# A recurrence layer with one step between its hand-overs, and its input-gate product moved to VectorE

**Profile.** The page is one execution under the profiler, slowest core; times in us unless marked ns, Lnnn a source line. Parts: engine busy times, 40 slices in busy tenths (PEclk is TensorE's granted clock), DMA queues, the critical chain, the costliest instruction groups (busy, mean ns, idle before and its releaser), DMA issues.

```text
span 2365.3 us, 41587 instructions; the slowest of 8 cores (2341.6 to 2365.3 us)
## 1 busy us (share of the span) xinstructions
PE 1697.3 (72%) x13174; PEld 896.1 (38%) x13174; DVE 1185.1 (50%) x2025; ACT 1107.4 (47%) x1647; POOL 456.6 (19%) x740
## 2 busy tenths in 40 slices
PE   3789897796565878888748777695444407799997
PEld 1344443352344555555424443242111103344443
DVE  0677756730545432222223444403578775666558
ACT  0111115532455888888736423434655635522225
POOL 1111105410000000000011332302333424400017
PEclk8889898898788999999979987787766658899998
DMA  9656527663000100000064764130000007412126
GB/s 156 169 159 179 156 49 215 156 136 62 8 15 9 32 9 9 12 12 8 4 149 81 126 143 108 54 84 18 1 1 0 2 17 224 155 37 36 36 90 217
DMA packets 56120, 185.30 MB, mean 78 GB/s; under 512 B 10000, under 2 KB 19552, under 8 KB 47136
## 3 DMA queue, kind: packets, MB, share of 16 engines
q0 software_dynamic: 25024, 97.36, 20.7%
q1 hardware_dynamic: 30880, 85.28, 11.1%
HBM read 203.20 MB, written 40.83 MB: 103 GB/s over the span
## 4 chain that ended last, share of the span: by engine, by line
PE 50%; DVE 15%; ACT 12%; issue 10%; DMA 9%; POOL 3%; DVEq 1%; SPq 0%; ACTq 0%; POOLq 0%
PE pq L550 18%; PE pq L411 6%; PE pq L1183 6%; ACT s_bp_pt L1192 6%; DVE s_c_uc L764 3%; PE pq L733 3%; PE pq L694 3%; PE pq L1251 2%; DMA s_bp_iq<-qc 2%; PE pq L891 2%; DMA s_cPG<-kvpool,s_cidx 2%; PE pq L779 2%; DVE s_bp_stg L1268 1%; PE pq L1072 1%; PE pq L1187 1%
## 5 line engine op out<-in xcount | busy, mean ns | idle before, releaser
L550 PE MATMUL pq<-s_XH,s_ring 128*128 128x512 bf16 (+1 forms) x2560 | 482.2, 347 | 46.0 <-DMA s_ring<-wt 30.1
L1192 ACT ACTIVATE s_bp_pt<-pq 128x1024 bf16<-128x1024 f32 (+1 forms) x480 | 436.1, 958 | 135.5 <-PE pq L1251 75.6
L550 PEld LDWEIGHTS pq<-s_XH,s_ring 128*128 128x128 bf16 x2560 | 218.1, 99 | 298.3 <-issue 75.7
L411 PE MATMUL pq<-s_ring,s_G 128*128 128x512 bf16 (+1 forms) x1088 | 277.9, 415 | 58.2 <-DMA s_ring<-wt 47.2
L1183 PE MATMUL pq<-s_bp_qa,s_bp_ks 128*128 128x512 bf16 (+3 forms) x640 | 181.6, 351 | 26.4 <-ACT s_bp_pt L1192 20.6
L779 PE MATMUL pq<-s_c_ub,s_ring 128*128 128x512 bf16 (+1 forms) x160 | 60.9, 528 | 175.3 <-ACT s_c_ub L774 175.3
L411 PEld LDWEIGHTS pq<-s_ring,s_G 128*128 128x128 bf16 (+1 forms) x1088 | 110.9, 105 | 198.1 <-issue 100.5
L1251 PE MATMUL pq<-s_bp_v,s_bp_pt 128*128 128x65 bf16 x3296 | 181.8, 195 | 0.5 <-ACT s_bp_pt L1192 0.5
L1251 PEld LDWEIGHTS pq<-s_bp_v,s_bp_pt 128*128 128x128 bf16 x3296 | 152.8, 98 | 63.5 <-issue 3.1
L557 ACT ACTIVATE s_a_t<-pq 128x512 f32<-128x512 f32 (+1 forms) x80 | 41.2, 515 | 288.2 <-PE pq L550 171.1
L1262 DVE TENSOR_SCALAR s_bp_sm<-pq 128x12 f32<-128x12 f32 x64 | 10.9, 171 | 282.8 <-PE pq L1251 281.1
(11 more groups left out here) (274 smaller groups left out, 2939.0 us busy)
## 6 DMA issues: line engine op xcount, KB each, us to landing
s_ring<-wt POOLq DMA_DIRECT2D x35, 1024.0 KB, 10.8
xres<-s_R SPq DMA_DIRECT2D x48, 512.0 KB, 3.0
s_R<-xres SPq DMA_DIRECT2D x48, 512.0 KB, 5.9
s_R<-xt SPq DMA_DIRECT2D x16, 512.0 KB, 5.5
yt<-s_R SPq DMA_DIRECT2D x16, 512.0 KB, 3.0
s_XH<-xT POOLq DMA_DIRECT2D x4, 1024.0 KB, 48.7
s_bp_qa<-s_G SPq DMA_DIRECT2D x32, 128.0 KB, 2.4
rowsT<-s_bp_stg SPq DMA_DIRECT2D x12, 256.0 KB, 7.7
```

The source lines that it names most:

```text
L411: fw.op("pe", lambda e: e.matmul(self.psum2[pi][0:n, h * 512:h * 512 + 512], lhsT=self.G[:, k, t0:t0 + n], rhs=w[:, k, :], start=(k == 0), ...
L550: fw.op("pe", lambda e: e.matmul(p_[:, 0:n], lhsT=w[:, k, q * 128:(q + 1) * 128], rhs=self.XH[:, k, t0:t0 + n], start=(k == 0), stop=(k == ...
L1192: fw.op("act", lambda e: e.activation(out=pt[:, 0:ncols], in_=ps_[:, 0:ncols], func=AF.Exp), reads=pbs[0:len(it["banks"])], writes=[ptb])
```

**Timings so far.**

| | before |
|---|---|
| time, median of 3 runs | 2369.77 us (2369.32 to 2421.25) |
| the profiled execution's own time | 2366.35 us |
| its span on the slowest core | 2365.3 us |
| busy over the span: TensorE, VectorE, ScalarE, GpSimd | 72%, 50%, 47%, 19% |
| last matmuls of z run to | 1604.9 us |
| first matmuls of the output projection of layer C on the chain of waits | 1962.7 us |
| VectorE, ScalarE, TensorE, GpSimd busy, 1725 to 1790 us | 48.56, 38.55, 28.05, 24.43 us of 65 |
| granted TensorE clock, 1560 to 1600 and 1725 to 1790 us | 1.00 and 0.66 |

**Reference program.**

```python
u, z = jnp.split(x @ w_in, 2, axis=-1)
uc, new_buf = causal_dwconv(u, buf, conv_w)          # width 4
uc = uc + conv_b
ub = uc.reshape(bsz, t_len, N_RG_BLOCKS, RG_BLOCK)   # 4 blocks of 256 channels
r = jax.nn.sigmoid(jnp.einsum('btni,nij->btnj', ub, w_a).reshape(bsz, t_len, D_RNN) + b_a)
i = jax.nn.sigmoid(jnp.einsum('btni,nij->btnj', ub, w_x).reshape(bsz, t_len, D_RNN) + b_x)
log_a = (-RG_C * jax.nn.softplus(-lam)) * r
a = jnp.exp(log_a)
b = jnp.sqrt(-jnp.expm1(2.0 * log_a)) * (i * uc)
b = b.at[:, 0].add(a[:, 0] * h0)
_, h = lax.associative_scan(combine, (a, b), axis=1)  # h[t] = a[t] * h[t-1] + b[t]
y = (jax.nn.silu(z) * h) @ w_out
...
x = layer_norm(ALPHA * x + y, ln_g[2], ln_b[2])
```

**Modification.**

- The loop has nine stages in place of seven: evacuation and cast become stages of their own (`evac`, `cast`), and each stage takes a unit one step after the stage before it. The projection runs four steps ahead of the gate functions (two before), and the scan four behind (five before). `s_c_uc` gets a third buffer pair.
- The input gate is written into `IU` itself, and the product (gate + 1) x uc is one in-place operation on VectorE, in place of a multiplication and an addition on GpSimd.
- The roots of a block run in two batches, token tiles 0 to 2 in step 3 of the block and tiles 3 and 4 in step 1 of the next.
- Weight tiles lie in the order c_u0, c_u1, c_wax, and the groups let `c_out0` be fetched from the third block on and `c_out1` after the last projection.
- The small constants of the gates are computed ahead of z.

```diff
@@ _weights_layout @@
     add("c_u0", _wtile(wc, np.arange(0, 512)))
+    add("c_u1", _wtile(wc, np.arange(512, 1024)))
     add("c_wax", np.concatenate([blk(inp["c_w_a"][0]), blk(inp["c_w_x"][0])], axis=1))
-    add("c_u1", _wtile(wc, np.arange(512, 1024)))
@@ layer_C @@
-            UC = [[(sb(f"uc{i}{kk}", [128, 512]), Buf()) for kk in range(2)] for i in range(2)]
+            UC = [[(sb(f"uc{i}{kk}", [128, 512]), Buf()) for kk in range(2)] for i in range(3)]
-            TH = [(sb(f"th{kk}", [128, 512]), Buf()) for kk in range(2)]
...
             def proj(i):
-                wu, wub = self.wtile("c_u0" if nb < 2 else "c_u1", group="c_u0")
+                grp = "c_u0" if nb < 2 else "c_u1"
+                wu, wub = self.wtile(grp, group=grp)
...
+            def cast(i):
+                for kk in range(2):
+                    uc, ucb = UC[i % 3][kk]
+                    ub, ubb = UB[i % 2][kk]
+                    fw.op("act", lambda e: e.activation(out=ub[:, 0:n], in_=uc[:, 0:n], func=AF.Identity), reads=[ucb], writes=[ubb])
...
             def gates(i):
-                wax, waxb = self.wtile("c_wax", group="c_u0")
-                for kk in range(2):
-                    uc, ucb = UC[i % 2][kk]
-                    ub, ubb = UB[i % 2][kk]
-                    fw.op("act", lambda e: e.activation(out=ub[:, 0:n], in_=uc[:, 0:n], func=AF.Identity), reads=[ucb], writes=[ubb])
+                wax, waxb = self.wtile("c_wax", group="c_u0" if nb < 2 else "c_u1")
...
             def rest1(i):
-                    fw.op("pool", lambda e: e.tensor_tensor(out=th[:, 0:n], in0=th[:, 0:n], in1=uc[:, 0:n], op=ALU.mult), reads=[thb, ucb], writes=[thb])
-                    fw.op("pool", lambda e: e.tensor_tensor(out=IU[:, kk, t0:t0 + n], in0=th[:, 0:n], in1=uc[:, 0:n], op=ALU.add), reads=[thb, ucb], writes=[iub[(kk, tt)]])
+                    fw.op("dve", lambda e: e.scalar_tensor_tensor(out=iu, in0=iu, scalar=1.0, in1=uc[:, 0:n], op0=ALU.add, op1=ALU.mult), reads=[iub[ka], ucb], writes=[iub[ka]])
...
-            def roots(nb):
-                for tt in range(5):
+            def roots(tts):
+                for tt in tts:
...
-            for i in range(-2, U + 5):
-                if i + 2 < U:
-                    proj(i + 2)
+            for i in range(-4, U + 4):
                 if 0 <= i + 1 < U:
-                    conv0(i + 1)
-                if i - 5 >= 0:
-                    scan(i - 5)
+                    cast(i + 1)
+                if 0 <= i + 2 < U:
+                    conv0(i + 2)
+                if 0 <= i + 3 < U:
+                    evac(i + 3)
+                if i + 4 < U:
+                    proj(i + 4)
+                if i + 4 == U - 1:
+                    self.wtile("c_wax", group="c_wax")
                 if 0 <= i < U:
                     act1(i)
                 if 0 <= i + 1 < U:
-                    conv(i + 1)
+                    gates(i + 1)
+                if i % 5 == 3 and 3 <= i < U:
+                    roots((0, 1, 2))
+                if i % 5 == 1 and 6 <= i:
+                    roots((3, 4))
+                if 0 <= i + 2 < U:
+                    conv(i + 2)
+                if 0 <= i - 4:
+                    scan(i - 4)
                 if 0 <= i < U:
                     rest1(i)
-                if 0 <= i + 1 < U:
-                    gates(i + 1)
-                if 0 <= i < U and i % 5 == 4:
-                    roots(i // 5)
```

More of the change, by code:

```diff
@@ L687, in layer_C @@
             cw = VEC["c_conv"][0]
+            lam = self.vec("c_lam")
+            fw.op("act", lambda e: e.activation(out=cl[:, 0:8], in_=lam, func=AF.Exp, scale=-1.0), reads=[self.b_vecs], writes=[clb])
+            fw.op("dve", lambda e: e.tensor_scalar(out=cl[:, 0:8], in0=cl[:, 0:8], scalar1=1.0, scalar2=None, op0=ALU.add), reads=[clb], writes=[clb])
+            fw.op("act", lambda e: e.activation(out=cl[:, 0:8], in_=cl[:, 0:8], func=AF.Ln), reads=[clb], writes=[clb])
+            fw.op("dve", lambda e: e.tensor_scalar(out=cl[:, 0:8], in0=cl[:, 0:8], scalar1=-4.0, scalar2=None, op0=ALU.mult), reads=[clb], writes=[clb])
+            fw.op("dve", lambda e: e.tensor_scalar(out=cl[:, 8:16], in0=self.vec("c_b_a"), scalar1=0.5, scalar2=None, op0=ALU.mult), reads=[self.b_vecs], writes=[clb])
+            fw.op("dve", lambda e: e.tensor_scalar(out=cl[:, 16:24], in0=self.vec("c_b_x"), scalar1=0.5, scalar2=None, op0=ALU.mult), reads=[self.b_vecs], writes=[clb])
+            fw.op("dve", lambda e: e.memset(cl[:, 24:25], 0.25), writes=[clb])
             for m in range(8):
@@ L697, in layer_C @@
                     fw.op("act", lambda e: e.activation(out=self.G[:, m, t0:t0 + n], in_=pz[:, 0:n], func=AF.Silu), reads=[pzb], writes=[self.gb[(m, tt)]])
[L698 to L705, removed]
             units = [(nb, tt) for nb in range(4) for tt in range(5)]
@@ L730, in proj, with evac @@
                     b_ = 2 * (i % 2) + kk
+                    for k in range(8):
+                        fw.op("pe", lambda e: e.matmul(self.psum[b_][:, 0:n], lhsT=wu[:, k, q * 128:(q + 1) * 128], rhs=self.XH[:, k, t0:t0 + n],
+                                                       start=(k == 0), stop=(k == 7)),
+                              reads=[wub, self.xb[(k, tt)]], writes=[self.psb[b_]])
+            def evac(i):
+                nb, tt = units[i]
+                t0, n = TT[tt]
+                for kk in range(2):
+                    m = 2 * nb + kk
+                    b_ = 2 * (i % 2) + kk
                     pu, pub = self.psum[b_], self.psb[b_]
[L732 to L735, removed]
                     if tt < 4:
@@ L787, in act1 @@
                     a_ = AA[:, kk, t0:t0 + n]
-                    th, thb = TH[kk]
+                    ka = (kk, tt)
                     fw.op("act", lambda e: e.activation(out=a_, in_=self.psum[4 + 2 * kk][:, 0:n], func=AF.Tanh, scale=0.5, bias=cl[:, 8 + m:9 + m]),
[L790 to L794, removed]
+                          reads=[self.psb[4 + 2 * kk], clb], writes=[aab[ka]])
+                    fw.op("act", lambda e: e.activation(out=IU[:, kk, t0:t0 + n], in_=self.psum[5 + 2 * kk][:, 0:n], func=AF.Tanh, scale=0.5, bias=cl[:, 16 + m:17 + m]),
+                          reads=[self.psb[5 + 2 * kk], clb], writes=[iub[ka]])
+                for kk in range(2):
+                    m = 2 * nb + kk
+                    a_ = AA[:, kk, t0:t0 + n]
+                    ka = (kk, tt)
+                    fw.op("act", lambda e: e.activation(out=a_, in_=a_, func=AF.Exp, scale=cl[:, m:m + 1], bias=cl[:, m:m + 1]), reads=[aab[ka], clb], writes=[aab[ka]])
+                    fw.op("act", lambda e: e.activation(out=E2(kk, tt), in_=a_, func=AF.Square), reads=[aab[ka]], writes=[e2b[ka]])
             def rest1(i):
@@ L799, in rest1 @@
                 for kk in range(2):
-                    uc, ucb = UC[i % 2][kk]
-                    th, thb = TH[kk]
-                    fw.op("pool", lambda e: e.tensor_tensor(out=th[:, 0:n], in0=th[:, 0:n], in1=uc[:, 0:n], op=ALU.mult), reads=[thb, ucb], writes=[thb])
-                    fw.op("pool", lambda e: e.tensor_tensor(out=IU[:, kk, t0:t0 + n], in0=th[:, 0:n], in1=uc[:, 0:n], op=ALU.add), reads=[thb, ucb], writes=[iub[(kk, tt)]])
-                    fw.op("dve", lambda e: e.tensor_scalar(out=E2(kk, tt), in0=E2(kk, tt), scalar1=1.0, scalar2=None, op0=ALU.min), reads=[e2b[(kk, tt)]], writes=[e2b[(kk, tt)]])
-            def roots(nb):
-                for tt in range(5):
+                    uc, ucb = UC[i % 3][kk]
+                    ka = (kk, tt)
+                    iu = IU[:, kk, t0:t0 + n]
+                    fw.op("dve", lambda e: e.scalar_tensor_tensor(out=iu, in0=iu, scalar=1.0, in1=uc[:, 0:n], op0=ALU.add, op1=ALU.mult), reads=[iub[ka], ucb], writes=[iub[ka]])
+                    fw.op("dve", lambda e: e.tensor_scalar(out=E2(kk, tt), in0=E2(kk, tt), scalar1=1.0, scalar2=None, op0=ALU.min), reads=[e2b[ka]], writes=[e2b[ka]])
+            def roots(tts):
+                for tt in tts:
                     for kk in range(2):
```

**Forecast.** The prediction took VectorE's own work to set the loop: about 246 us plus 20 for filling and stops, ending 266 us after projections begin. Gains of 75 + 8, about 82 us, gave 2288 us, range 2264 to 2322.

**Effect.** Faster: a run takes 4.1% less time than it did.

The changed kernel took 2267.38 us (median of 4 runs) beside 2369.55 us of the kernel before: 0.9587 of its time, 95% interval 0.9545 to 0.9629. The medians take in one slow execution of each kernel (2329.41 and 2421.25 us), which the ratio leaves out.

The account below looks back on a forecast made before the run.

Parts of the forecast that it names:

- VectorE runs nearly without stops, and its own work sets the loop: Recurrence loop: with a step between all hand-overs, VectorE's work of about 246 us sets the length.
- 75 us of gain: Recurrence loop: scans end near 1871 us on the timeline instead of near 1946.
- 83 + 91 + 28 + 16 = 218 us: VectorE's loop work: 96 taps 83 us, 32 scan groups 91, 32 new products 28, 32 clamps and a gap 16.
- The small units, the filling and the stops: Recurrence loop: four small units estimated at 28 us; filling the pipeline and stops around root batches at 20 us.
- The wait named: Loop before: ScalarE and TensorE wait for VectorE's convolution, as several hand-overs of one unit fall into one step; no size given.
- VectorE is slowed beside GpSimd's products: Convolution taps in the loop: 1.07 us on average beside GpSimd's products, 0.75 us when starting ahead of them.
- Of the 15 us of weight transfer, 8 are won: After the last scan: output weights lie ready, but residual rows are still fetched late, so 8 of 15 us count.
- 75 + 8: Whole kernel: 75 us from the loop plus 8 us from the weight transfer, summed to about 82 us.
- The strongest way to the other side: Loop: scan waits for roots, ScalarE for the scan's buffer; only the weight wait goes, about 2355 us; within 2%: 0.12.
- ScalarE would stay below VectorE's load: Recurrence loop: ScalarE's extra table loads leave it below VectorE's load; no size given.

**Why the prediction was right, and where its terms were off.**

**The main cause** of the 102 us is the order of the recurrence loop, which gave 60 of them. Before, ScalarE's cast, the gate matmuls, the next projection, its evacuation, the first tap of the convolution and the gate functions followed each other in one ring through the in-order queues of ScalarE and TensorE, with VectorE's slow taps beside the gate functions. With only the products moved to VectorE, an ordinary turn still took 15.85 us for 12.3 us of VectorE's work. ScalarE's waits for projection results of full size came to 74.7 us over the loop before, and to 3.4 us after. The new order took 59.8 us from the loop with the products on GpSimd (339.5 to 279.7 us) and 59.9 us with them on VectorE (315.2 to 255.3 us). Of that at most 3.4 us belong to the constants computed earlier: VectorE's first tap came 1613.54 - 1604.91 = 8.6 us after the first projection before, and 1605.08 - 1599.90 = 5.2 us after it now. With the added step at the evacuation alone the loop took 245.9 us, with the added step at the cast alone 257.5, so one cut of the ring is enough.

TensorE's granted clock does not explain the gain of the order: it was 0.66 over the loop before and 0.68 with the new order and the products on GpSimd, where the 59.8 us were already won. Two things came with every kernel of the new order and were not tested by themselves: the third buffer pair of the convolution's result, and gate functions in which the tanh operations of both channel tiles come ahead of the exponentials (a part of the change that the list of changes does not name). Nor did any run add one step to the old order.

**VectorE runs nearly without stops, and its own work sets the loop: right, with more stops than estimated.** VectorE was busy for 69% of the loop before and 79% after, and runs whole steps of 12.34 us without waiting. The loop was forecast to end 266 us after the first projection and ended after 255.3; 75 us of gain were forecast and 84 measured. Two terms were off and partly cancelled. The work of the 16 full units was priced at 83 + 91 + 28 + 16 = 218 us and measured 16 x 12.34 = 197 us: a product and a clamp were priced at 1.36 us together and take 0.94 from start to start, a tap at 0.86 and takes 0.79, while a scan group takes 2.85 us where 2.84 were priced. The small units, the filling and the stops were estimated at 28 + 20 = 48 us and took 255 - 197 = 58. That the loop came within 11 us is in part the luck of these two errors.

**Which wait made the ring: named in part.** The prediction said that ScalarE and TensorE wait for VectorE's convolution because several hand-overs fall into one step. The hand-overs are right. The wait named is the smaller one: ScalarE's casts waited 22.7 us for the taps in the loop before, and its evacuations 74.7 us for the projection.

**VectorE is slowed beside GpSimd's products: right, and moving them is worth 24 us.** Moving the products cut the loop by 24.3 us in the old order and by 24.4 us in the new one. How much of it is the slowing and how much GpSimd's own time for a product was not separated. VectorE's busy time in the old order fell from 234 to 203 us although it does 22 us of products itself: a tap went from 1.04 to 0.75 us on average over the loop, a clamp from 0.81 to 0.42. The Trainium skill's page "SBUF — State Buffer", section "Who interferes with whom", says that a VectorE instruction with two inputs in SBUF contends with a GpSimd instruction that reads SBUF; the taps agree, with the numbers just given.

**Of the 15 us of weight transfer, 8 are won: right in kind, half in size.** The forecast took only the transfer on the chain and let the residual rows take back half of it. The gap between the last scan and the first residual operation was 21.3 us, since the first output projection comes after the transfer, and became 5.3 us: 16 us won. With the weight order and groups of before put back into the changed kernel it was 22.6 us again, and the loop stayed at 255.3, so the weights' place is the cause. (The scans before ended at 1944.4 us, not near 1946, and 75 + 8 is 83, not 82; neither changes a reading.)

**The strongest way to the other side**, a step that lasts as long as before because the scan waits for roots and ScalarE for the scan's buffer, did not come. Putting the roots in one batch and the scan five units behind, as before, left the loop at 255.3 us, so two batches instead of one give nothing. The batches themselves still stop VectorE: 16 us of its waits for the first tap follow them. That ScalarE would stay below VectorE's load held, but narrowly: 192 us busy in the loop, table loads included, against 200.

**What the sum does not hold.** The loop and the gap give 84.2 + 16.0 = 100.2 us. The rest of the kernel took 5 us longer (400.2 to 405.1 us), which no run isolates. The remaining 7 us of the 102 lie ahead of the loop, where the work is all but the same and the cores of one execution differ by up to 40 us; no run shows them to be an effect of the change.

**In-order queues.** The first tap of a unit waited on ScalarE behind an evacuation that it did not need. The Trainium skill's page "PSUM — Partial Sum Buffer", section "Engine vs sequencer instructions", calls the queues of ScalarE, VectorE and GpSimd strict FIFO; the turn of 15.85 us agrees.

**What to carry to other kernels.**

Where no engine is full, follow the waits for one whole step and look for a ring that comes back to its own engine through other queues; its length, not any engine's work, is the step, and one added step of distance at one place can be enough. Try each place alone: here the loop was 9.4 us shorter without the cast's own step, in a kernel that also had the square roots at the end of the step. Before giving GpSimd a share of VectorE's elementwise work, compare the same VectorE operation with and without GpSimd beside it: 104 us of GpSimd's work (118.8 to 14.6 us busy when it was moved) saved VectorE nothing here and cost the loop 24 us.

**What the runs showed of the hardware that was not expected.**

- The two gains add up: 24.3 and 24.4 us for the product in either order, 59.8 and 59.9 us for the order with either product. In the old order VectorE was idle for over 100 us, yet its shorter work still shortened the loop: ScalarE's casts waited 22.7 us for the taps before, and 3.7 us with the products moved.
- The clamp, which reads one input from SBUF, was slowed beside GpSimd in a larger proportion than the taps: 0.42 us without the products there, 0.81 on average before, 1.02 with the products back on GpSimd in the new order; a tap took 0.75, 1.04 and 0.93.
- The loop repeats to within 0.4 us across all cores of an execution, while it begins up to 40 us apart.
